# Input tiles staged in nine buffers with their squares per token tile, parameter vectors moved forward, and the FFN norm and token sums worked out by column pieces

### What does this kernel compute?

```python
def layer(x, pos, lp, ...):
    m, ... = mixer(rms_norm(x, lp['ln_mix_g']), pos, lp, ...)
    x = x + m                                   # mixer ends with @ lp['w_out']
    h = rms_norm(x, lp['ln_ffn_g'])
    x = x + (jax.nn.silu(h @ lp['w_gate']) * (h @ lp['w_up'])) @ lp['w_down']
    return x, ...
```

### Which lines change?

At the start nine staging buffers take the eight prompt tiles and the sample tile, and their loads are issued at once from two queues, ahead of all but two constants. ScalarE squares each token tile after its copy into `xT`, and TensorE sums the squares of tile t-1 right after the transposes of tile t. Layer 0's parameter vectors are loaded after the first weight block, and layer 1's after the fourth; their semaphore is split by layer. Every norm now works in four banks of 264 columns instead of three of 352. The first weight sums of the FFN move ahead of the last output-projection job. The FFN norm is done by column piece (two strided 264-column halves per feature tile), each followed by its token sums, which are four instructions of 4 x 264 columns in place of sixteen of 264. TensorE starts P1 after the norm pieces of the first four feature tiles, P6 after the third token sum, and P4 after the fourth.

```diff
-        ftmp = xflat[:, 3 * 4 * NH:3 * 4 * NH + 6 * TP].rearrange("p (c i t) -> p c i t", c=2, i=3)
+        ftmp = xflat[:, 12 * NH:15 * NH].rearrange("p (i c t) -> p c i t", c=2, i=3)
...
-        nrs = hT[0:96, 7, 0:TB]
-
-        xstage = region((big, 0), 2, D)
+        nrs = hT[:, 7, 0:TP]
+
+        xstage = region((big, 0), NTT + 1, D)
+        xsq = [region((sil, NT * i), KT, P) for i in range(2)]
...
-        FF_T = Steps(*names("", 2, 4, 4))
+        FF_T = Steps(*[f"{c}{x}" for c in range(2) for x in (*names("h", KT), "T3", "T1", "T2", "T4")])
...
+            for t in range(0, NTT, 2):
+                sp.dma_start(xstage[:, t, :], I["x_prompt"][0, P * t:P * t + P, :]).then_inc(x_in[t], 16)
+            sp.dma_start(xstage[0:NS, NTT, :], I["x_sample"].rearrange("b t d -> (b t) d")).then_inc(x_in[NTT], 16)
             RFC = [C_R + P * m for m in ROW] + [C_FL]
-            for j in range(RING):
-                load(0, j, w_block(0, w_in, RFC[j]))
+            load(0, 0, w_block(0, w_in, RFC[0]))
...
+            parameters(0)
+            for j in range(1, RING):
+                load(0, j, w_block(0, w_in, RFC[j]))
+            parameters(1)
...
             const(blk[:, :], "blk")
+            for t in range(1, NTT, 2):
+                pool.dma_start(xstage[:, t, :], I["x_prompt"][0, P * t:P * t + P, :]).then_inc(x_in[t], 16)
...
-            for u in range(2):
-                pool.dma_start(xstage[:, u, :], I["x_prompt"][0, P * u:P * u + P, :]).then_inc(x_in[u], 16)
-            with pool.Fori(1, NTT // 2) as t:
-                for u in range(2):
-                    pool.wait_ge(xt_pe, t * 2 + u - 1)
-                    pool.dma_start(xstage[:, u, :], I["x_prompt"][0, bass.ds((t * 2 + u) * P, P), :]).then_inc(x_in[u], 16)
...
-                for b in range(3):
-                    last = mm(ps[32 * b:32 * b + 32, 6, 0:TB], ones[:, 0:32], nsq[:, k % 2, TB * b:TB * b + TB], k == 0, k == KT - 1)
+                for b in range(4):
+                    last = mm(ps[32 * b:32 * b + 32, 6, 0:TP], ones[:, 0:32], nsq[:, k % 2, TP * b:TP * b + TP], k == 0, k == KT - 1)
...
-                for b in range(3):
-                    last = mm(ps[:, 3 + b, 0:TB], share[32 * b:32 * b + 32, :], nrs[32 * b:32 * b + 32, :])
+                for b in range(4):
+                    last = mm(ps[:, 4 + b, 0:TP], share[32 * b:32 * b + 32, :], nrs[32 * b:32 * b + 32, :])
...
+            def x_sums(t):
+
+                n = P if t < NTT else NS
+                pe.wait_ge(x_sq, t + 1)
+                pieces = [(a, min(P * t + n, TP * (a // TP + 1))) for a in sorted({P * t, *(TP * b for b in range(4) if P * t < TP * b < P * t + n)})]
+                for a, e in pieces:
+                    b = a // TP
                     for k in range(KT):
-                        last = tr(ps[:, 4 * u + k // 4, P * (k % 4):P * (k % 4) + P], xstage[:, u, P * k:P * k + P])
...
+                        last = mm(ps[32 * b:32 * b + 32, 6, a - TP * b:e - TP * b], ones[:, 0:32], xsq[t % 2][:, k, a - P * t:e - P * t], k == 0, k == KT - 1)
...
+            for t in range(NTT + 1):
+                pe.wait_ge(x_in[t], 16)
+                pe.wait_ge(xt_ev, t + 1)
+                for k in range(KT):
+                    if t < NTT:
+                        last = tr(ps[:, 4 * (t % 2) + k // 4, P * (k % 4):P * (k % 4) + P], xstage[:, t, P * k:P * k + P])
+                    else:
+                        last = tr(ps[:, 0, NS * k:NS * k + NS], xstage[0:NS, t, P * k:P * k + P])
+                last.then_inc(xt_pe, 1)
+                if t:
+                    x_sums(t - 1)
+            x_sums(NTT)
...
                             if first and u == "g":
-                                pe.wait_ge(ff_t, FF_T.at(l, f"{c}33"))
+                                pe.wait_ge(ff_t, FF_T.at(l, f"{c}h3"))
                             product(it, u, c, "P1", 0, True)
+                            if first and u == "g":
+                                pe.wait_ge(ff_t, FF_T.at(l, f"{c}T2"))
                             product(it, u, c, "P6", 1, True)
...
+                            if first and u == "g":
+                                pe.wait_ge(ff_t, FF_T.at(l, f"{c}T4"))
                             product(it, u, c, "P4", 1, False)
...
-                norm(l, 1, "ln_ffn")
...
+                for j in range(J_OUT, J_FF):
+                    if j == J_FF - 1:
+                        FF_S.start()
+                        weight_sums(0, 0)
...
+                    norm_sq(2 * l + 1, j - J_OUT)
+                on((n_pe, NRM_PE.at(2 * l + 1, "rows")))
                 v.sem_inc(passed, 1)
-                FF_S.start()
-                weight_sums(0, 0)
                 ft = lambda n: (ff_t, FF_T.at(l, n))
                 for c in range(2):
                     x = right(c)
-                    for k in range(4):
-                        FF_T.mark(v.tensor_tensor(x["P7"][:, k, :], x["P3"][:, k, :], x["P5"][:, k, :], ALU.subtract), ff_t, f"{c}{k}0")
...
+                    halves = lambda a, k: a[:, k, :].rearrange("p (h t) -> p h t", h=2)[:, :, TP * c:TP * c + TP]
+                    for k in range(KT):
+                        FF_T.mark(v.scalar_tensor_tensor(halves(hT, k), halves(xT, k), col("ln_ffn", k), ps[:, 4 + c:7 + c:2, 0:TP], ALU.mult, ALU.mult), ff_t, f"{c}h{k}")
+                    if c == 0:
+                        on((x_out, l * (16 * KT) + 16 * KT))
+                    on(ft(f"{c}h{KT - 1}"))
+                    FF_T.mark(v.tensor_tensor(x["P7"], x["P3"], x["P5"], ALU.subtract), ff_t, f"{c}T3")
+                    on(ft(f"{c}T3"))
+                    FF_T.mark(v.tensor_tensor(x["P5"], x["P5"], x["P1"], ALU.subtract), ff_t, f"{c}T1")
+                    on(ft(f"{c}T1"))
+                    FF_T.mark(v.tensor_tensor(x["P6"], x["P3"], x["P5"], ALU.subtract), ff_t, f"{c}T2")
+                    on(ft(f"{c}T2"))
+                    FF_T.mark(v.tensor_tensor(x["P4"], x["P2"], x["P6"], ALU.subtract), ff_t, f"{c}T4")
...
+            for t in range(NTT + 1):
+                n = P if t < NTT else NS
+                a.wait_ge(xt_ev, t + 3)
+                if t >= 2:
+                    a.wait_ge(x_sum, t - 1)
+                act(xsq[t % 2][:, :, 0:n], xT[:, :, P * t:P * t + n], ACT.Square).then_inc(x_sq, 1)
```

More of the change, by code:

```diff
@@ L323, in build @@
         tcomb = xflat[:, 0:3 * 4 * NH].rearrange("p (i k t) -> p i k t", i=3, k=4)
-        ftmp = xflat[:, 3 * 4 * NH:3 * 4 * NH + 6 * TP].rearrange("p (c i t) -> p c i t", c=2, i=3)
+        ftmp = xflat[:, 12 * NH:15 * NH].rearrange("p (i c t) -> p c i t", c=2, i=3)
         SX = KT * P
-        sx_last = xflat[:, 3 * 4 * NH + 6 * TP:3 * 4 * NH + 6 * TP + 512].rearrange("p (k f) -> p k f", k=4)
+        sx_last = xflat[:, 15 * NH:15 * NH + 512].rearrange("p (k f) -> p k f", k=4)
         scomb = [[region((wdf, FT * P + 1536 * u + 512 * i), 4, P) for i in range(3 - u)] for u in range(2)]
@@ L352, in build @@
         consts_in = sem("consts_in")
-        x_in = [sem("x_in0"), sem("x_in1")]
-        params_in, cols_in, cols_ready = sem("params_in"), sem("vectors_in"), sem("vectors_ready")
+        x_in = [sem(f"x_in{t}") for t in range(NTT + 1)]
+        x_sq, x_sum = sem("x_squared"), sem("x_summed")
+        params_in, cols_ready = sem("params_in"), sem("vectors_ready")
+        cols_in = [sem("vectors_in0"), sem("vectors_in1")]
         loaded = [sem(f"loaded{i}") for i in range(RING)]
@@ L394, in build @@
         NPARAM = 8
-        NCOLS_IN = DEPTH * 16
+        NCOLS_IN = 16
         def evac_at(l, j):
@@ L524, in _, with parameters @@
             sp.wait_ge(one_done, 3)
-            with nc.allow_non_contiguous_dma("short parameter vectors"):
-                for i in range(DEPTH):
+            def parameters(i):
+                with nc.allow_non_contiguous_dma("short parameter vectors"):
                     for name, src, n in vecs:
                         c = COLS[name][0]
-                        sp.dma_start(cols_all[:, i, c:c + n], I[src][i, :].rearrange("(m p) -> p m", p=P)).then_inc(cols_in, 16)
+                        sp.dma_start(cols_all[:, i, c:c + n], I[src][i, :].rearrange("(m p) -> p m", p=P)).then_inc(cols_in[i], 16)
                     for h in range(RH):
                         r = slice(HD * (h % 2), HD * (h % 2) + HD)
-                        sp.dma_start(cols_all[r, i, COLS["rk"][0] + h:COLS["rk"][0] + h + 1], I["rwkv_r_k"][i, h, :].unsqueeze(1)).then_inc(cols_in, 16)
+                        sp.dma_start(cols_all[r, i, COLS["rk"][0] + h:COLS["rk"][0] + h + 1], I["rwkv_r_k"][i, h, :].unsqueeze(1)).then_inc(cols_in[i], 16)
                     for name, src in (("qn", "fox_qn_g"), ("kn", "fox_kn_g")):
                         for k in range(2):
-                            sp.dma_start(cols_all[HD * k:HD * k + HD, i, COLS[name][0]:COLS[name][0] + 1], I[src][i, :].unsqueeze(1)).then_inc(cols_in, 16)
```

(77 more changed lines are left out.)

### What did one profiled run look like?

One profiled execution on the slowest core, in us unless ns is written; L12 is line 12 of the kernel. 1 busy time (PEld: TensorE's weight loads), 2 busy tenths in 40 slices (PEclk: granted clock), 3 DMA queues, 4 the chain that ended last, 5 costly groups with the idle time before them and its releaser, 6 DMA issues.

```text
span 4741.8 us, 58317 instructions
## 1 busy us (share of the span) xinstructions
PE 4221.7 (89%) x21598; PEld 3142.5 (66%) x21598; DVE 1401.9 (30%) x3031; ACT 738.0 (16%) x1345; POOL 330.6 (7%) x563
## 2 busy tenths in 40 slices
PE   7888798977788999999998888889677989999998
PEld 4677576755455888876656775768454568888665
DVE  3345214024323333310034441220443143333001
ACT  1222101034200111100022220110442011111000
POOL 1000002211110000000000000021112000000000
PEclk9989695989888999999999887879897989999998
DMA  3300110112341111121113001001126211111212
GB/s 80 23 0 0 33 32 10 34 42 80 123 158 54 36 44 44 49 69 37 43 32 14 0 0 42 22 20 24 56 71 231 75 35 43 44 44 42 71 36 67
DMA packets 273319, 232.32 MB, mean 49 GB/s; under 512 B 24124, under 2 KB 237184, under 8 KB 271888
## 3 DMA queue, kind: packets, MB, share of 16 engines
q1 hardware_dynamic: 243776, 142.66, 11.9%
q0 software_dynamic: 29392, 87.62, 5.7%
HBM read 206.05 MB, written 24.18 MB: 49 GB/s over the span
## 4 chain that ended last, share of the span: by engine, by line
PE 82%; DVE 7%; issue 5%; ACT 3%; DMA 1%; another core or an unknown queue 0%; DVEq 0%; POOL 0%; POOLq 0%; ACTq 0%; SPq 0%
PE ps L859 78%; PE ps L863 4%; ACT wd L2462 1%; DVE hT L1580 1%; DMA big<-in_x_prompt 0%; ACT wd L2470 0%; DVE big L1801 0%; ACT big L2439 0%; DMA wd<-in_state_rwkv 0%; DVE sil L1573 0%; DVE big L1809 0%; DMA big<-in_cache_fox_k 0%; DVE big L1769 0%; DVE big L1762 0%
## 5 line engine op out<-in xcount | busy, mean ns | idle before, releaser
L859 PE MATMUL ps<-hT,ring 128*128 128x352 f32 (+1 forms) x3712 | 1063.8, 440 | 58.8 <-DVE xT L2161 40.1
L859 PEld LDWEIGHTS ps<-hT,ring 128*128 128x128 f32 x3712 | 712.6, 193 | 373.2 <-DVE xT L2161 42.2
L859 PE MATMUL ps<-big,wd 128*128 128x352 f32 (+3 forms) x2576 | 702.9, 432 | 11.2 <-DVE big L1771 7.6
L859 PEld LDWEIGHTS ps<-big,wd 128*128 128x128 f32 (+2 forms) x2576 | 457.0, 190 | 251.9 <-issue 17.5
L859 PE MATMUL ps<-xT,ring 128*128 128x264 f32 x1408 | 342.3, 386 | 0.1
L859 PE MATMUL ps<-big 128*128 128x128 f32 (+5 forms) x1520 | 264.1, 346 | 54.4 <-POOL big L701 14.8
L859 PEld LDWEIGHTS ps<-xT,ring 128*128 128x128 f32 x1408 | 267.4, 190 | 46.5 <-DVE xT L2178 0.9
L859 PEld LDWEIGHTS ps<-big 128*128 128x128 f32 (+3 forms) x1520 | 212.9, 225 | 93.3 <-issue 23.8
L863 PE MATMUL ps<-ident,big 128*128 128x128 f32 (+5 forms) x998 | 175.7, 327 | 108.6 <-ACT big L2325 28.1
L859 PE MATMUL ps<-ring,hT 128*128 128x128 f32 (+1 forms) x2304 | 261.5, 275 | 0.0
L859 PEld LDWEIGHTS ps<-ring,hT 128*128 128x128 f32 (+1 forms) x2304 | 256.9, 183 | 5.2 <-issue 2.4
(11 more groups left out here) (371 smaller groups left out, 3935.2 us busy)
## 6 DMA issues: line engine op xcount, KB each, us to landing
ring<-in_w_in SPq DMA_DIRECT2D x60, 512.0 KB, 3.8
ring<-in_w_gate SPq DMA_DIRECT2D x44, 512.0 KB, 4.1
ring<-in_w_up SPq DMA_DIRECT2D x44, 512.0 KB, 4.0
wd<-in_w_down SPq DMA_DIRECT2D x16, 1408.0 KB, 7.2
big<-in_cache_fox_k SPq DMA_DIRECT2D x64, 256.0 KB, 5.5
big<-in_cache_fox_k POOLq DMA_DIRECT2D x64, 256.0 KB, 5.6
big<-in_cache_fox_v SPq DMA_DIRECT2D x64, 256.0 KB, 4.9
big<-in_cache_fox_v POOLq DMA_DIRECT2D x64, 256.0 KB, 4.9
```

The lines of the kernel that those rows point to most:

```text
L859: return pe.matmul(out, lhsT, rhs, start=start, stop=stop, skip_group_check=True)
```

### How fast was the old version?

| what | value |
|---|---|
| time, median of 3 | 4746.04 us (4736.3 to 4746.28) |
| the profiled execution, its own time | 4743.37 us |
| its span | 4741.8 us |
| TensorE (PE) busy | 4221.7 us, 89% |
| VectorE (DVE) busy | 1401.9 us, 30% |
| ScalarE (ACT) busy | 738.0 us, 16% |
| mean granted TensorE clock | 0.919 of full |
| share of the chain that ended last | PE 82%, DVE 7%, issue 5%, ACT 3%, DMA 1% |

### Did it help?

Change in run time: -0.33%.

The kernel after takes 4724.33 us (median of 9 runs) beside 4740.01 us for the kernel before on the same chip: a ratio of 0.9967 with a 95% interval of 0.9954 to 0.9980, which is 15.7 us less (9.5 to 21.8). The forecast was 4726 us, from a kernel before of 4746.04 us. The profiled executions are 12.4 us apart (spans 4741.8 and 4729.4 us).

What follows compares the result with a forecast made beforehand. The prediction placed the gain where TensorE stands idle, at the start and ahead of each layer's FFN. It summed 9.5 + 8.5 + 2 = 20 us saved and forecast 4726 us, range 4714 to 4737.

Steps and rivals of the forecast that it cites:

- 9.5 us at the start: Start of the kernel: issuing all input loads first lets Ln start near 40 us instead of 49.65, gaining 9 to 10 us.
- 8.5 at the FFNs: FFN beginnings of two layers: 5.3 us gained a layer, less 1 us a layer for P7 at low clock.
- 2 for shorter norms: Norms over the whole kernel: sums in four banks instead of three and shorter Ln and Exp give perhaps 2 us.
- the first tile at about 7 us: Start: with all input loads issued first, the first tile comes at about 7 us; the first transpose had waited until 11.46.
- a pace of 3.7 us a tile: Start: TensorE sets the pace with eight transposes and eight equally wide sum matmuls, about 3.7 us a tile.
- the charge for the low clock: FFN beginning: P7 may now begin at the low clock level where before it had risen, charged 1 us a layer.
- The rival of the forecast: Start: TensorE falls to half clock between bursts, transposes and sums grow some 30 us, about 4757 us; given little, slower 0.03.
- the prediction had 21.5 us: FFN beginning: VectorE's norm pieces, token sums and waits up to u2 take 21.5 us instead of 26.8, gaining 5.3 a layer.
- the early start of the first product, P1: FFN beginning: P1 starts earlier, but u2 is still behind both column pieces, so the gain stays 5.3 us a layer.

### Why was the prediction right in direction and total, and where its steps missed?

**The main cause.** The kernel is faster because all its input is loaded at once, ahead of the parameter vectors, into nine buffers, and because VectorE's work ahead of each FFN is shorter. In the traces the first projection runs 13.5 us earlier, the two FFN beginnings (with their norms) are passed 5.4 and 5.2 us sooner, and the other norms and down projections give about 2 us: 26 us in all. With the start alone the kernel was 8.5 us faster (4.3 to 12.8), with the norms and FFN alone 10.9 us (5.2 to 16.6), with both 15.7 us (9.5 to 21.8) and, timed again, 14.2 us (8.5 to 19.9). The prediction said 20 us. Some 10 to 12 us of the 26 never reach the end; code that the change does not touch gives them back.

**The total came close partly by luck.** The forecast added 9.5 us at the start, 8.5 at the FFNs and 2 for shorter norms, and nothing for the rest. The traces show 13.5, about 8 and about 5, and a loss of some 10 to 12 us in the rest: two terms that were too small stood against one that was missing. And the forecast was taken from a kernel before of 4746.04 us, while the one timed beside the kernel after took 4740.01. What can be compared is the gain: 20 us forecast, 15.7 measured, 14.2 when timed again.

**The start: mechanism right, size too small, and a clock misread.** The prediction put the first tile at about 7 us (7.9 measured) and took a pace of 3.7 us a tile: eight transposes and eight sums of squares on TensorE, each at the 0.23 us that a transpose took in the kernel before. Ln, ScalarE's first step in the first norm, was to start near 40 us instead of 49.65; it started at 36.5. The sums came as priced (1.94 us for eight). For the transposes 0.23 us was already the price at the low clock. The profile prints a granted clock of 1.00 for the start of the kernel before, and the prediction leaned on that, but eight transposes took 1.97 us there and take 1.10 us once TensorE is kept at work, which makes a tile 3.0 us. The product P7 shows the same step where the printed clock is 0.50 and 1.00: 3.79 and 2.05 us for equal instructions. The transfers of the start do not explain it: eight transposes took 1.97 us at a DMA share of 0.50 (30 to 38 us of the kernel before) and 1.10 at 0.82 (15 to 34 us of the kernel after). So the printed clock of the first stretch was wrong; the durations of equal instructions showed the level. By the Trainium skill, page "TensorE: Matmul & The Clock Gate", section "Part 1: The HAM clock gate", an idle TensorE runs at 1.2 GHz and rises to 2.4 GHz after sustained work; the trace agrees, with 1.97 us falling to 1.10.

The prediction priced the start as one step, early loads and squares per token tile together. The squares per tile do not help. With the nine buffers kept and the squares back on VectorE by feature tile, Ln started at 33.6 us, 3.0 us earlier: copies then follow each other at 1.24 us a tile, while transposes plus sums hold TensorE for 3 us a tile. The early loads give 16.1 us and the squares per tile cost 3.0. The change in the start is thus not at its best, though in total time one execution cannot resolve those 3 us.

**The FFN: mechanism right, the charge for the low clock and the shorter norm too small.** TensorE's product P7 waits for u2, a VectorE step that stands behind all norm multiplications and token sums in VectorE's queue. From the first norm multiplication to u2 the prediction had 21.5 us, and 21.1 were measured (26.8 before). It also said that the early start of the first product, P1, is worth nothing by itself, because u2 stays behind both column pieces; that held. The charge for P7 at the low clock was 1 us a layer; it is 1.7 to 1.8. With P1 held back so that the products ahead of P7 (P1, P6 and P5) run up to u2 without a gap, P7 takes 2.05 us instead of 3.79. Starting work early and then waiting cost more than starting late. From the norm multiplication on the net is thus 3.9 us a layer (4.3 forecast). About 1.5 us a layer come from the shorter norm ahead of it, and about 2 us over the kernel from the down projections and the norms that follow them. That term of norms and sums is about 5 us; it was forecast as 2.

**What the sum left out: the untouched recurrences.** The prediction took the rest of the kernel as fixed. The RWKV recurrences between the projections, many short dependent matmuls, were not. Between the instructions that start at 185 and 250 us of the kernel before, the kernel after needs 69.6 us instead of 64.8. VectorE, ScalarE and GpSimd are busy equally long, TensorE 52.8 us instead of 48.8, at a mean clock of 0.80 instead of 0.84. A stretch of layer 1 grows from 425.0 to 433.5 us in the same way. The untouched stretches together gave back 13.7 us in one profile of the kernel after and 14.0 us in another, and not at the same places (4.7 and 9.0 us in the two layers in one, 8.7 and 5.3 in the other). It is no artefact of one trace: the intervals of both timings exclude 24 us or more.

**What stays open.** All six profiled kernels with the new start lost 4.7 to 9.9 us between 150 and 250 us of the kernel before; the two profiles with the old start (the kernel before, and the norms and FFN alone) did not, the second even gained 2.2 us. That hints at the start's change, but the traces also show another order. Where the clock falls to 0.50 near the beginning of the recurrence differs from execution to execution, and the length goes with it. In layer 0 it fell 1.7 and 1.0 us ahead of the first VectorE instruction with the old start, and between 0.5 us ahead and 1.3 us behind with the new. In a stretch of layer 1 a fall 1.2 us behind that instruction went with 75.9 us and 0.8 us with 79.0 (both with the old start), 0.4 to 0.6 us with 81.4 to 82.1, and earlier falls with 85.1 to 87.7. Whether the start's change moves the falls, or they only came so in these eight executions, is not shown; no run set their place on purpose. The longer idle time before the first transpose is excluded: with all loads held back by 13 us the time grew by 13.2 us, and the stretch took 70.7 us beside 69.6 and 73.4 without the hold. Chance in single executions does not explain why the medians of both timings give back 10 to 12 us; the cause of that stays open. By the same page of the Trainium skill, section "What's actually happening", the monitor's window runs freely and does not reset when a kernel starts, so transitions differ from run to run; the two profiles of the same program, with losses of 8.6 and 4.8 us in the same stretch, agree with that.

**The rival of the forecast.** The prediction's strongest rival had TensorE fall to half clock between bursts in the new start, for 4757 us. The low clock at the start was real, but in the kernel before, and its price was already in the durations from which the forecast was made. With the change it was left after 15 us.

### What carries over to other kernels?

Take the clock level from the durations of equal instructions, above all near the start, not from the printed clock alone. Loading all input tiles at once, ahead of what is needed later, was the whole gain at the start; work moved into that phase has to be priced on the engine that then sets the pace. Where stages of short dependent matmuls run at a changing clock, a sum of saved microseconds need not arrive: here about 15 of 26 did, so such a sum wants a wider range for the stages that were not touched. One profile on each side cannot tell such a loss from chance: in one execution the untouched code of one layer took 23.2 us more. Release early work only where it can run on without a gap into the work that matters.

### What did the runs show of the hardware that was not expected?

- The profile printed a clock of 1.00 for 10 to 38 us of the kernel before, while eight transposes took 1.97 us; at work without a break eight took 1.06 to 1.10 us.
- One program's stretch, 64.8 us long in the kernel before, differed by 3.8 us between two executions (69.6 and 73.4), by TensorE's busy time and clock alone.
- The recurrence's length went with the place of the clock's fall near its beginning: in layer 1 from 75.9 us (fall 1.2 us behind its first VectorE instruction) to 87.7 us (0.2 us behind).
- With the squares on VectorE by feature tile, groups of eight transposes with 0.15 to 0.19 us between them and no other matmuls took 1.06 us each, not 1.97.
- With the new start, the Square on ScalarE was followed by a table load of 1.28 us ahead of Ln; in the kernel before, the load for Ln had run at 1.18 us, long before it was needed. It was hidden: Ln then waited only 0.19 us for TensorE. By the Trainium skill, page "ScalarE activation tables: per-element evaluation and per-set limits", section "What a function is on this engine", a change of set costs one load of 1283 ns; the trace agrees.
